# Seven-product blocks for the up and pooled-gate projections, and identity products ahead of the last sums

## The chip, the cores and the metric

One Trainium2 chip, one core. The metric is the device time of one execution in microseconds, lower is better. PE is TensorE's matmul queue, DVE VectorE, ACT ScalarE, POOL GpSimd and SP the engine that issues most DMAs. Everything is f32.

## The reference

One layer of a decoder step for 544 tokens (512 of a prompt, 8 sequences of 4) with 1024 channels. With `u = x * (1 + scale) + shift`:

```python
z, xbc, dt, q, k, v, ig, fg, og, up, gl = split(u @ w_in)
y_ssd  = rms_norm(ssd_scan(silu(causal_conv(xbc)), dt) * silu(z))   # chunks of 128 tokens
y_m    = head_norm(mlstm_scan(q, k, v, ig, fg)) * sigmoid(og)
y_pool = (trailing_mean(up) - up) @ pool_w * pool_scale             # windows 2, 4, 8, 16 by channel group
g      = sigmoid(gl + gate_b)                                       # three gates of 1024 channels
merged = g0 * (y_ssd @ w_br_ssd) + g1 * (y_m @ w_br_mlstm) + g2 * (y_pool @ w_br_pool)
x      = layer_norm(ALPHA * x + (1 + gate_a) * (merged @ w_out))
x      = layer_norm(ALPHA * x + (1 + gate_f) * moe(x))              # 16 experts, two per token
```

The states after the step (SSD, conv, mLSTM, pool) are outputs too.

## The kernel before

**Weight blocks.** All projections are cut into blocks of 256 output channels, (name, i), whose weights (1 MB each) pass through a ring of four buffers. `ORDER` is the order of the blocks on PE. SP loads a block when the fourth block before it is done.

**Two ways to compute a block.** A *dense* block is 32 calls of `mm` (8 input tiles, 2 output tiles, 2 halves of 272 tokens). A *fast* block (`FAST_BLOCKS`) halves channels, inputs and tokens and forms the block from seven products P1, p6, p7, p5, P2, Q4, p3 of four calls each, 28 in all (`fast_part`; its units are half products, 14 a block). For it POOL makes four sums of weight quarters (`sum_weights`, an `add` at L551), VectorE once makes four *forms* of the input, F5, F6, F7, F3 (`make_forms`), ScalarE copies P1 out of PSUM (`fast_keep`) and later the finished corner (`fast_c11`), and VectorE makes five sums from PSUM (`fast_second`, `fast_part3`, `fast_c22`, `fast_c21`, `fast_c12`). The next block's P1 waits for c11 of the one before. Fast before the change: z, xbc, qkvo, gate0, gate1, br1. Dense: up, gate2, br0, br2.

**Order of the stages.** Gate rows and the fast blocks of z and xbc, with the causal convolutions on VectorE. Then the SSD scan: eight steps (4 chunks, 2 groups). In each step PE has three small pieces (`ssd_in`, `ssd_mid`, `ssd_back`), and between them `fill(s, part)` puts a block in three parts: up 0 to 3 in steps 0 to 3, gate2 0 in step 4, `pool_linear` in step 5 (n 0 to 3, 4 and 5, 6 and 7), br2 0 in step 6, gate2 1 in step 7. Within a step VectorE prepares inputs and exponents, ScalarE takes the exponential, VectorE multiplies (`ssd_weights`, L1996), and only then can `ssd_mid` start. POOL computes the windows of one channel group at a time from the up output, in `pooled(0)` to `pooled(3)`; `pool_linear` waits for them by `pool_d`. After the scan come the sample sequences, with gate2 2, gate2 3 and br2 1 to 3 between their pieces; VectorE decays and updates the states (L2074, L2080). Then the qkvo blocks, the mLSTM scan, the br1 blocks with conditioning rows between them (`ada_block`, `ada_spread`, and `row_pieces` on VectorE, which frees their PSUM by `row_used`), the output projection, the experts, and the last sums: two rows per token come back by an indirect DMA (`back_got`), PE adds them with diagonal matrices for five chunks (L1397), VectorE adds the residual (`residual`), ScalarE takes the statistics and VectorE normalises.

Each engine's queue is in program order; all waits are semaphores written out by hand.

Of the kernel before, what the change touches and what calls it, by code (L numbers as in the profile page):

```python
# [86 lines left out]
FAST_BLOCKS = IN_BLOCKS + QKV_BLOCKS + SCAN_BLOCKS + BR1_BLOCKS  # L87
# [69 lines left out]
def program(nc, wstream, xT, cT, cst, vec, wgate, segm, wrt, wexp, ssd0, conv0, caug0, m0, pool0, pool_raw, xrows, rowv,  # L157
            y_out_rows, ssd_p, conv_p, cm_p, mm_p, pool_p, ssd_s, conv_s, cm_s, mm_s, pool_s, pool_old,
            u2rows, yrows, rowcopy):
    with ExitStack() as ctx:  # L160
# [66 lines left out]
        SQ = [G[:, i, :] for i in (0, 1, 4, 6)]  # L227
# [22 lines left out]
        in_forms = [proj[:, t:t + 2, :].rearrange("p a t -> p (a t)").rearrange("p (q t) -> p q t", q=4) for t in (20, 22, 24, 26)]  # L250
        four_tiles = lambda t: t.rearrange("p (q t) -> p q t", q=4)
        f7 = uT[:, 0:4, HALF:NT]
        qkv_forms = [four_tiles(work[:, 0:1088]), four_tiles(work[:, 2564:3652]), f7, four_tiles(work[:, 6656:7744])]
# [4 lines left out]
        late_sums = [shared[:, a:a + 512].rearrange("p (q n) -> p q n", q=4) for a in (0, 512, 1024)]  # L258
        br1_out = work[:, 0:2 * NT].rearrange("p (m t) -> p m t", m=2)
# [63 lines left out]
        def forms_of(name, i):  # L323

            if (name, i) in SCAN_BLOCKS:
                return scan_forms
            return {"qkvo": qkv_forms, "br1": br1_forms}.get(name, in_forms)

        def sums_of(name, i):

            return late_sums if (name, i) in SCAN_BLOCKS + BR1_BLOCKS else in_sums

        def out_tile(name, i, m):
# [5 lines left out]
            if name == "gate0":  # L339
                return gs[:, m, :]  # L340
            return proj[:, qkv_tile(2 * i) + m if name == "qkvo" and i < 12 else 2 * i - 12 + m if name == "qkvo"
                        else 20 + 2 * i + m if name == "gate1" else 12 + 2 * i + m, :]
# [181 lines left out]
        def _(pool):  # L524
# [28 lines left out]
            def sum_weights(name, i):  # L553

                b, n = AT[name, i], FAST[name, i]
                XT1, XT2, XT4 = sums_of(name, i)
                pool.wait_ge(w_loaded[b % RING], 16 * (b // RING))
                if n:
                    pool.wait_ge(group_done, after(*FAST_BLOCKS[n - 1], "p5"))
# [5 lines left out]
                if n:  # L565
                    pool.wait_ge(group_done, after(*FAST_BLOCKS[n - 1], "Q4"))
# [17 lines left out]

            pool.wait_ge(conv_pre, 13)
# [149 lines left out]
        def _(pe):  # L735
# [35 lines left out]
            def fast_part(name, i, x, first, last_):  # L771
# [7 lines left out]
                formed = {"z": 0, "xbc": 0, "br1": 11}.get(name, 8 if (name, i) in SCAN_BLOCKS else 4)  # L779
                for u in range(first, last_):  # L780
                    p, half = order[u // 2], u % 2
                    if half == 0:
# [13 lines left out]
                        elif p == "p7":  # L796
                            pe.wait_ge(weight_sums, WSUMS * n + 3)
                            pe.wait_ge(forms_ready, 8 if formed == 4 else formed + 3)
# [11 lines left out]
                        else:  # L810
                            pe.wait_ge(forms_ready, 11 if formed == 8 else formed + 4)
# [146 lines left out]
            def fill(s, part):  # L958
# [8 lines left out]
                if part == 0:  # L967
# [45 lines left out]
            dense_half("gate2", 2, uT, 0)  # L1013
# [4 lines left out]
            dense_half("gate2", 2, uT, 1)  # L1018
# [370 lines left out]
            pe.wait_ge(dg_ready, 10)  # L1389
            for c, (t0, L) in enumerate(CHUNKS):  # L1390
# [8 lines left out]
                last.then_inc(cmb_psum, 1)  # L1399

        @block.scalar
        def _(act):
# [106 lines left out]
            def gate_half(b, i):  # L1509

                n = 8 * MERGES.index(b) + i
                act.wait_ge(group_done, done(f"gate{b}", i // 2, i % 2))
                if n >= 2:
                    act.wait_ge(gate_used, n - 1)
# [1173 lines left out]
```

## Time and profile before

| what | us |
|---|---|
| median of 3 runs (lowest, highest) | 1346.94 (1345.51, 1347.34) |
| the profiled execution: its time, its span | 1347.89, 1345.7 |
| PE busy | 1256.1 (93%) |
| PE weight loads (beside the matmuls) | 911.0 (68%) |
| VectorE busy | 637.3 (47%) |
| GpSimd busy | 347.1 (26%) |
| ScalarE busy | 247.4 (18%) |

The span runs from the first to the last instruction. Times in the rows below are from its start. A row of a timeline has the start, the duration, the engine, the line of the kernel, the operation, what it writes and reads, and the number of instructions merged; in brackets stands the idle time of the engine before it and what ended it. One call of `mm` in f32 leaves two matmul records. Line L551 is `add`, L819 the products of fast blocks, L759 dense blocks, L1426 `fast_c11`, L1783 to L1812 the five sums.

### The profile page before, as it was taken

To read this page: it belongs to the slowest core of one execution; us is meant where nothing else is said; L and a number is where in the kernel's file an instruction comes from. 1 tells how busy PE (TensorE), PEld (TensorE's weight loads), DVE (VectorE), ACT (ScalarE), POOL (GpSimd) and SP (SyncE) were. 2 spreads that over 40 slices of the span, in tenths; PEclk is the share of its full clock that TensorE was granted. 3 is DMA by queue.
4 is the path that set the end of the run, shared out by engine and by line. 5 is a ranking of instruction groups with operands and counts; after the bars stand their busy time and mean duration, and the time that the engine had idled before them with its cause. 6 is when DMAs were issued, how large, how long until landed. Compare 5 with 4: busy or idle time off the path is not lost.

```text
span 1345.7 us, 15197 instructions
## 1 busy us (share of the span) xinstructions
PE 1256.1 (93%) x5860; PEld 911.0 (68%) x5860; DVE 637.3 (47%) x1158; ACT 247.4 (18%) x399; POOL 347.1 (26%) x350
## 2 busy tenths in 40 slices
PE   5989999999999999999999999998999989999954
PEld 2667888877877888888887777766668644444421
DVE  0768565555447132236566566563464581111117
ACT  1221221121111010012222222320100111111114
POOL 0434325980002243431111044441200010000020
PEclk9989999999999999999999999999999999999987
DMA  9711332122524212223122355548660546999933
GB/s 389 281 69 65 102 93 86 59 96 66 190 91 157 94 63 94 92 107 85 45 87 50 136 172 188 189 150 319 249 255 33 207 172 222 342 340 356 326 127 124
DMA packets 46615, 214.26 MB, mean 159 GB/s; under 512 B 5457, under 2 KB 19121, under 8 KB 32329
## 3 DMA queue, kind: packets, MB, share of 16 engines
q1 hardware_dynamic: 32720, 158.18, 32.8%
q0 software_dynamic: 13824, 55.13, 11.6%
q8 instruction: 46, 0.75, 0.2%
q14 instruction: 25, 0.20, 0.0%
HBM read 181.60 MB, written 32.05 MB: 159 GB/s over the span
## 4 chain that ended last, share of the span: by engine, by line
PE 76%; DVE 11%; DMA 9%; ACT 2%; issue 1%; POOL 0%; SPq 0%; DVEq 0%; ACTq 0%; POOLq 0%
PE PS L819 30%; PE PS L759 17%; PE PS L1339 5%; PE PS L1240 4%; DMA proj<-in_wexp 3%; PE PS L1357 3%; DMA ring<-in_wstream 2%; DMA ring<-in_wexp 2%; DMA G<-in_rowv 1%; PE PS L1184 1%; PE PS L923 1%; PE PS L954 1%; PE PS L837 1%; DVE proj L1907 1%; PE PS L1114 1%
## 5 line engine op out<-in xcount | busy, mean ns | idle before, releaser
L819 PE MATMUL PS<-uT,ring 128*128 128x272 f32 x736 | 185.7, 397 | 2.9 <-ACT merged L1426 2.9
L819 PEld LDWEIGHTS PS<-uT,ring 128*128 128x128 f32 x736 | 139.4, 191 | 34.2 <-issue 6.2
L759 PE MATMUL PS<-proj,ring 128*128 128x272 f32 x512 | 121.5, 393 | 1.6 <-ACT proj L1529 1.6
L759 PE MATMUL PS<-uT,ring 128*128 128x272 f32 x512 | 120.7, 393 | 0.0
L759 PEld LDWEIGHTS PS<-uT,ring 128*128 128x128 f32 x512 | 96.4, 190 | 23.9 <-issue 5.2
L759 PEld LDWEIGHTS PS<-proj,ring 128*128 128x128 f32 x512 | 96.3, 190 | 22.9 <-ACT proj L1529 2.1
L551 POOL TENSOR_TENSOR shared<-ring 128x512 f32<-128x512 f32 x16 | 20.4, 1275 | 225.2 <-PE PS L819 175.8
L819 PE MATMUL PS<-proj,ring 128*128 128x272 f32 x288 | 73.6, 401 | 3.2 <-DVE proj L1798 1.6
L1339 PE MATMUL PS<-proj,work 128*128 128x512 f32 x160 | 71.9, 603 | 4.2 <-DMA proj<-in_wexp 4.2
L551 POOL TENSOR_TENSOR work<-ring 128x512 f32<-128x512 f32 x22 | 29.5, 1341 | 168.5 <-PE PS L819 168.4
L819 PEld LDWEIGHTS PS<-proj,ring 128*128 128x128 f32 x288 | 55.1, 193 | 17.3 <-issue 6.0
L551 POOL TENSOR_TENSOR work<-work,ring 128x512 f32<-128x512 f32 x44 | 60.7, 1380 | 1.9 <-POOL ring L551 0.2
L2478 DVE TENSOR_TENSOR work<-work,PS 128x256 f32<-128x256 f32 x16 | 6.7, 422 | 112.5 <-ACT work L1701 111.4
L1240 PE MATMUL PS<-ring,merged 128*128 128x256 f32 x256 | 57.3, 381 | 0.0
L1339 PEld LDWEIGHTS PS<-proj,work 128*128 128x128 f32 x160 | 30.1, 194 | 39.5 <-issue 36.0
L707 POOL DMA_INDIRECT work<-u_rows,ridx x16 | 15.8, 989 | 150.6 <-PE PS L1330 125.1
L1240 PEld LDWEIGHTS PS<-ring,merged 128*128 128x128 f32 x256 | 47.9, 190 | 7.5 <-issue 1.3
L551 POOL TENSOR_TENSOR ring<-ring 128x512 f32<-128x512 f32 x38 | 51.6, 1357 | 0.0
L819 PE MATMUL PS<-G,shared 128*128 128x272 f32 x192 | 50.2, 401 | 0.0
L819 PE MATMUL PS<-work 128*128 128x272 f32 x192 | 47.9, 392 | 0.0
L551 POOL TENSOR_TENSOR shared<-shared,ring 128x512 f32<-128x512 f32 x32 | 44.1, 1378 | 1.3
L819 PE MATMUL PS<-uT,work 128*128 128x272 f32 x176 | 43.9, 392 | 0.0
(512 smaller groups left out, 2037.3 us busy)
## 6 DMA issues: line engine op xcount, KB each, us to landing
ring<-in_wstream SPq DMA_DIRECT2D x79, 1024.0 KB, 5.0
proj<-in_wexp SPq DMA_DIRECT2D x10, 3072.0 KB, 13.3
ring<-in_wexp SPq DMA_DIRECT2D x6, 3072.0 KB, 12.7
expert_rows<-proj SPq DMA_DIRECT2D x16, 512.0 KB, 13.2
proj<-in_caug POOLq DMA_DIRECT2D x10, 514.0 KB, 6.0
out_cm_s<-proj POOLq DMA_DIRECT2D x10, 514.0 KB, 6.9
proj<-in_wstream SPq DMA_DIRECT2D x4, 1024.0 KB, 9.6
expert_rows<-proj POOLq DMA_DIRECT2D x1, 4096.0 KB, 14.3
```

Source lines behind the costliest of these rows:

```text
L551: g_.tensor_tensor(dst, x, y, ALU.add).then_inc(weight_sums, 1)
L707: pool.indirect_dma_start(X3[b % NBUF], None, u2rows, bass.IndirectOffsetOnAxis(ap=ridx[:, b:b + 1], axis=0)).then_inc(x_got[b % NBUF], 16)
L759: last = mm(acc(mi)[:, h, :], wblk(b % RING, kt, mi), rhs[:, kt, h * HALF:(h + 1) * HALF], start=kt == 0, stop=kt == KT - 1)
L819: last = mm(PS[:, bank, 0:HALF], w[:, q, :], t[:, q, :], start=new and q == 0, stop=q == 3, skip_group_check=True)
L837: last = mm(PS[32 * j:32 * j + 32, ada_bank(n), 0:256], cTs[:, kt, :], (ahead(b) if b < RING else ring[:, b % RING, :])[:, kt * 256:(kt + ...
L923: last = mm(PS[:, 4, (h - 8 * g) * 64:(h - 8 * g + 1) * 64], Es[:, h * P:(h + 1) * P], xdt[:, h * 64:(h + 1) * 64], start=True, stop=True)
L954: last = mm(acc(n % 2)[:, h, :], ring[:, b0 % RING, (g * 2 + k) * 256 + m * P:(g * 2 + k) * 256 + m * P + P], upt[:, 2 * g + k, h * HALF:( ...
L1114: last = mm(PS[:, 4 + j, 0:257], qs[:, (2 * h + k) * P:(2 * h + k + 1) * P], CT[:, h, k, :], start=False, stop=k == 1)
L1184: mm(PS[:, 5 + m % 3, 0:257], km[32 * r:32 * r + 32, jh, k * P:(k + 1) * P], vs[32 * r:32 * r + 32, :], start=True, stop=True, tile_positi ...
L1240: last = mm(PS[:, 2 * (c % 2) + i // 2, i % 2 * 256:i % 2 * 256 + 256], merged[:, kt, t0:t0 + P], ring[:, b % RING, kt * 256:(kt + 1) * 25 ...
L1339: last = mm(PS[:, 2, :], XT3[b % NBUF][:, kt, :], E3[b % NBUF][:, kt * 512:(kt + 1) * 512], start=kt == 0, stop=kt == KT - 1)
L1357: last = mm(PS[:, 4 + n, :], HT3[b % NBUF][:, f * P:(f + 1) * P], E3[b % NBUF][:, 4096 + f * 1024 + n * 512:4096 + f * 1024 + (n + 1) * 51 ...
```

## The change

1. The up and gate2 blocks (`MID_BLOCKS`) become fast blocks. `fill` issues 8, 4 and 2 of their 14 units. POOL makes their weight sums between its other work (up 1 and 3 into `odd_sums`, the others into `late_sums`; each set waits for products of an earlier fast block), VectorE and ScalarE their evacuations.
2. All fast blocks after xbc and z use one set of forms, `scan_forms` in `G`. VectorE copies three of them there from `in_forms` behind (z, 3), once the stores of conv and the row copies have landed; F7 is now written in place over a quarter of `uT` at the start, behind the gate products. The forms that VectorE made ahead of the qkvo blocks and the copies among them go.
3. c11 of (xbc, 0) moves ahead of `row_exponentials` on ScalarE.
4. In the br1 stage one `row_pieces` moves ahead of the merging of the block before.
5. Before the last sums PE multiplies the identity 24 times with 512 columns of constants, into a bank that nobody reads, and the first chunk's sums are handed over by halves.

```diff
-FAST_BLOCKS = IN_BLOCKS + QKV_BLOCKS + SCAN_BLOCKS + BR1_BLOCKS
+MID_BLOCKS = [("up", i) for i in range(4)] + [("gate2", i) for i in range(4)]
+FAST_BLOCKS = IN_BLOCKS + MID_BLOCKS + QKV_BLOCKS + SCAN_BLOCKS + BR1_BLOCKS
...
@@ sum_weights (POOL) @@
+    before_ = FAST_BLOCKS[n - 2] if name == "up" and i > 1 else FAST_BLOCKS[n - 1]
+    if name == "up" and i < 2:
+        before_ = IN_BLOCKS[-1]
+        pool.wait_ge(group_done, after(*before_, "p3"))
     if n:
-        pool.wait_ge(group_done, after(*FAST_BLOCKS[n - 1], "p5"))
+        pool.wait_ge(group_done, after(*before_, "p5"))
...
@@ POOL, behind the conv stores @@
     pool.wait_ge(stored, n_stored[0])
+    pool.wait_ge(rows_copied, 48)
+    pool.wait_ge(tok_ready, 4)
+    sum_weights("up", 0)
+    sum_weights("up", 1)
...
@@ pooled(g) @@
-    pool.wait_ge(up_copied, 2 * g + 2)
+    pool.wait_ge(c11_out, FAST["up", g] + 1)
+    pool.wait_ge(sums_out, SUMS * (FAST["up", g] + 1))
...
     for g in range(4):
+        if g < 3:
+            sum_weights(*MID_BLOCKS[g + 2])
         pooled(g)
+    sum_weights("gate2", 1)
...
+    sum_weights("gate2", 2)
     for n in range(4):
+        if n == 2:
+            sum_weights("gate2", 3)
         pool.wait_ge(ssd_updone, n + 1)
...
@@ pool_linear (PE) @@
     if n0 == 0:
         wait_block(b0)
+        pe.wait_ge(c11_out, e + 1)
+        pe.wait_ge(sums_out, SUMS * e + 2)
...
@@ fill (PE) @@
-    if part == 0:
+    if name != "br2":
+        fast_part(name, i, rhs, *((0, 8), (8, 12), (12, FAST_UNITS))[part])
...
@@ PE, before the last sums @@
     pe.wait_ge(dg_ready, 10)
+    for _ in range(24):
+        mm(PS[:, 7, :], ident, C[:, 0:512], start=True, stop=True)
     for c, (t0, L) in enumerate(CHUNKS):
...
-    last.then_inc(cmb_psum, 1)
+        last.then_inc(cmb_psum, 1)
...
@@ ACT @@
     fast_keep("xbc", 0)
+    fast_c11("xbc", 0)
     row_exponentials()
     z_rest(1)
-    fast_c11("xbc", 0)
...
@@ ACT, step s of the scan, x = the block of the step (up 0 to 3, gate2 0, in step 7 gate2 1) @@
+    if x:
+        fast_keep(*x)
     act.wait_ge(ssd_seg, s + 1)
     do(nc.scalar.activation(e, e, ACT.Exp), ssd_exp)
+    if x:
+        fast_c11(*x)
...
@@ VectorE, make_forms @@
+    if x is uT:
+        dve.wait_ge(gates_psum, 1)
     do(v.tensor_tensor(F7, corner(x, 0, 1), corner(x, 0, 0), ALU.subtract), forms_ready)
...
     fast_third("z", 3)
+    dve.wait_ge(stored, 80)
+    dve.wait_ge(rows_copied, 48)
+    for k in (0, 1, 3):
+        do(v.tensor_copy(scan_forms[k], in_forms[k]), forms_ready)
...
@@ VectorE, step s of the scan @@
     ssd_inputs(s)
     ssd_exponents(s)
+    if 1 <= s <= 5:
+        fast_c12(*MID_BLOCKS[s - 1])
+    if x:
+        fast_second(*x)
     ssd_weights(s)
+    if x:
+        fast_part3(*x)
     ssd_results(s)
+    if x:
+        fast_c22(*x)
     ssd_finish(s)
+    if x:
+        fast_c21(*x)
...
@@ VectorE, sample states @@
     for n in range(4):
         sample_decay(n)
+        if n == 3:
+            fast_second("gate2", 3)
+            fast_part3("gate2", 3)
         sample_state(n)
...
-    F5, F6, F7, F3 = qkv_forms
-    do(v.tensor_tensor(F5, corner(uT, 0, 1), corner(uT, 1, 1), ALU.subtract), forms_ready)
-    do(v.tensor_tensor(F6, corner(uT, 0, 0), F5, ALU.subtract), forms_ready)
-    do(v.tensor_tensor(F3, corner(uT, 1, 0), F6, ALU.subtract), forms_ready)
...
@@ VectorE, br1 block i @@
     if i:
-        row_pieces(N_ADA_FIRST + 3 * i - 2)
         row_pieces(N_ADA_FIRST + 3 * i - 1)
...
+    if i < 3:
+        row_pieces(N_ADA_FIRST + 3 * i + 1)
     dve.wait_ge(c11_out, FAST["br1", i] + 1)
...
@@ VectorE, residual(0) @@
+    for n in range(2):
+        h = slice(512 * n, 512 * n + 512)
+        dve.wait_ge(cmb_psum, n + 1)
+        do(v.tensor_tensor(a[:, h], PS[0:L, n, :], gate[:, h], ALU.mult), cmb_g if n else dve_step)
+        do(v.scalar_tensor_tensor(r[:, h], r[:, h], ALPHA, a[:, h], ALU.mult, ALU.add), ln2_sum if n else dve_step)
```

ScalarE's squares move from `G` to `work`, since `G` now holds the forms.

## Rows read from the trace of the kernel before

**Rows 1.** Chain that ended last, SSD scan: start us, us, what
```profile
208.29 11.00 PE PS L759 x48
```

**Rows 2.** Timeline of VectorE, step 1 of the SSD scan
```profile
214.81 1.23 DVE L1996 TENSOR_TENSOR work<-work 128x1024 f32<-128x1024 f32 x1 [1.19 <-ACT work L1545]
```

**Rows 3.** Timeline of PE in the SSD scan
```profile
200.50 2.00 PE L923 MATMUL PS<-work 128*128 128x64 f32 x16 [0.77 <-DVE work L1996]
...
219.13 1.90 PE L923 MATMUL PS<-work 128*128 128x64 f32 x16
...
308.11 3.90 PE L954 MATMUL PS<-proj,ring 128*128 128x272 f32 x16 [1.24 <-ACTq L1532]
```

**Rows 4.** Timeline of GpSimd (POOL), 150 to 301 us
```profile
173.44 1.29 POOL L551 TENSOR_TENSOR work<-ring 128x512 f32<-128x512 f32 x1 [7.71 <-PE PS L819]
...
179.45 1.08 POOL L528 DMA_DIRECT2D out_conv_s<-merged  x1
213.26 0.74 POOL L528 DMA_DIRECT2D out_pool_p<-proj  x1 [32.72 <-ACT proj L1522]
...
231.48 0.82 POOL L528 DMA_DIRECT2D out_pool_p<-proj  x1 [2.65 <-ACT proj L1522]
...
251.21 0.79 POOL L528 DMA_DIRECT2D out_pool_p<-proj  x1 [0.61 <-POOL proj L627]
...
300.12 0.59 POOL L627 TENSOR_TENSOR proj<-merged,proj 128x32 f32<-128x32 f32 x2
```

**Rows 5.** Timeline of PE, 30 to 130 us
```profile
40.45 10.38 PE L872 MATMUL PS<-uT,gs 128*68 128x272 f32 x32 [2.33 <-DVE uT L1757]
...
94.74 3.96 PE L819 MATMUL PS<-uT,ring 128*128 128x272 f32 x8 [2.93 <-ACT merged L1426]
```

**Rows 6.** Timeline of ScalarE (ACT), 48 to 130 us
```profile
88.62 0.66 ACT L1463 ACTIVATE G<-G 16x544 f32<-16x544 f32 x1 [6.72 <-DVEq L1878]
...
94.22 0.38 ACT L1426 ACTIVATE merged<-PS 128x272 f32<-128x272 f32 x1
```

**Rows 7.** Timeline of VectorE, 48 to 193 us
```profile
48.71 2.24 DVE L1774 TENSOR_TENSOR proj<-uT 128x1088 f32<-128x1088 f32 x1
...
88.67 0.44 DVE L1790 TENSOR_TENSOR merged<-PS,merged 128x272 f32<-128x272 f32 x1
...
101.70 0.44 DVE L1783 TENSOR_TENSOR proj<-PS,proj 128x272 f32<-128x272 f32 x1 [7.76 <-PE PS L819]
...
106.83 1.55 DVE L1904 TENSOR_SCALAR proj<-merged,V 128x512 f32<-128x512 f32 x1
...
187.14 0.83 DVE L1955 COPY xs<-proj 128x1280 f32<-128x1280 f32 x1
...
192.96 0.69 DVE L1979 TENSOR_TENSOR work<-PS,tg 128x512 f32<-128x512 f32 x1 [0.78 <-ACT proj L1458]
```

**Rows 8.** DMA issues: queue, count, size, us from issue to landing
```profile
out_conv_s<-merged POOLq DMA_DIRECT2D x1, 192.0 KB, 14.3
```

**Rows 9.** Chain of work that ended last, at the end of the kernel
```profile
1291.95 3.71 PE PS L1357 x8
...
1308.91 5.50 PE PS L1397 x8
...
1314.43 1.24 DVE proj L2521
```

**Rows 10.** Stretch: us, busy time by engine (instructions), granted clock, DMA share, GB/s
```profile
1308.90:1312.00 3.10, 3.09 (x4) 1.49 (x5) 0.00 (x0) 0.00 (x0) 2.44 (x3) 0.50 0.93 342
```

**Rows 11.** Timeline of VectorE, the sample states
```profile
412.39 2.87 DVE L2074 TENSOR_TENSOR proj<-proj,exl 128x512 f32<-128x512 f32 x4
```

**Rows 12.** Timeline of PE, the (br1) blocks
```profile
928.95 0.67 PE L848 MATMUL PS<-G,C 128*128 128x256 f32 x2 [2.98 <-DVE gs L2313]
...
930.10 3.79 PE L819 MATMUL PS<-proj,ring 128*128 128x272 f32 x8
```

**Rows 13.** Timeline of PE, identity products already in the kernel (`busy(7, 2)`)
```profile
1082.08 6.28 PE L1261 MATMUL PS<-C 128*128 128x512 f32 x14
```

More of the change, by code:

```diff
@@ L226, in program @@
         no_rows = proj[:, 28:30, :].rearrange("p a t -> p (a t)")[:, 0:D]
-        SQ = [G[:, i, :] for i in (0, 1, 4, 6)]
+        SQ = [work[:, a:a + NT] for a in (0, 2048, 7168, 7712)]
+        inv_sd = work[:, 1028:1028 + NT]
         cpad = merged[:].rearrange("p a t -> p (a t)")
@@ L323, in forms_of @@
         def forms_of(name, i):
[L325 to L327 removed]
+            return {"z": in_forms, "xbc": in_forms, "br1": br1_forms}.get(name, scan_forms)
         def sums_of(name, i):
[L331 removed]
+            if (name, i) in IN_BLOCKS:
+                return in_sums
+            return odd_sums if name == "up" and i % 2 else late_sums
         def out_tile(name, i, m):
@@ L565, in sum_weights @@
                 if n:
-                    pool.wait_ge(group_done, after(*FAST_BLOCKS[n - 1], "Q4"))
+                    pool.wait_ge(group_done, after(*before_, "Q4"))
                 add(XT4, XT2, quarter(b, 1, 0))
@@ L778, in fast_part @@
                 wide = order is SERIES_WIDE
-                formed = {"z": 0, "xbc": 0, "br1": 11}.get(name, 8 if (name, i) in SCAN_BLOCKS else 4)
+                formed = {"z": 0, "xbc": 0, "br1": 7}.get(name, 4)
                 for u in range(first, last_):
@@ L1507, in _, with scan_sigmoids @@
             z_rest(3)
[L1509 to L1514, printed above, removed]
-                nc.scalar.activation(halves(gs[:, i % 2, :]), acc(i % 2), ACT.Sigmoid,
-                                     bias=vv("gate_b", 8 * b + i)).then_inc(gate_ready, 1)
-                act.wait_ge(gate_ready, n + 1)
-                act.sem_inc(acc_free[i % 2], 1)
-            def up_half(i):
-                act.wait_ge(group_done, done("up", i // 2, i % 2))
-                nc.scalar.copy(halves(upt[:, i, :]), acc(i % 2)).then_inc(up_copied, 1)
-                act.wait_ge(up_copied, i + 1)
-                act.sem_inc(acc_free[i % 2], 1)
+            def scan_sigmoids(name, i):
+                n = FAST[name, i]
+                act.wait_ge(c11_out, n + 1)
+                act.wait_ge(sums_out, SUMS * (n + 1))
+                for m in range(2):
+                    t = out_tile(name, i, m)
+                    if name == "qkvo":
+                        nc.scalar.activation(t, t, ACT.Sigmoid).then_inc(og_ready, 1)
+                    else:
+                        nc.scalar.activation(t, t, ACT.Sigmoid, bias=vv("gate_b", 8 * int(name[-1]) + 2 * i + m)).then_inc(gate_ready, 1)
             def pool_half(i):
@@ L2068, in _ @@
             do(v.tensor_tensor(ytok[0:L, :], ytok[0:L, :], banks(4, 2)[0:L, :], ALU.add), ssd_ytok)
+            fast_second("gate2", 2)
+            fast_part3("gate2", 2)
             def sample_decay(n):
```

98 lines of the change are left out of this document (47 added, 51 removed).

## Prediction

> **What bounds the kernel now.** I read the page's busy shares first, then the chain of work that ended last, then the list of what PE waited for, and last the timelines of each engine around each edited place. PE is busy 93% of the span, so the reader is to look for the places where PE's stream is the chain itself and for those where it stands still. In the SSD scan it is the chain: 48 matmul records run gapless in 11.00 us [rows 1], 0.229 us each. One call of `mm` leaves two records, so a call costs 0.458 us. Two other things have room there. VectorE and ScalarE, which prepare a step's weights, are ready early: VectorE's product ends at 214.81 + 1.23 = 216.04, and PE takes it at 219.13 [rows 2, 3], 3.1 us later. GpSimd's four `pooled` calls run from 213.26 to 300.71 [rows 4], and PE starts on the last one's result at 308.11 [rows 3], 7.4 us later. Both margins are smaller than what the change takes from PE there. Elsewhere PE waits at three places that the change touches: before 94.74 [rows 5], before 928.95 [rows 12], and before 1308.91, for rows from DRAM [rows 9].
>
> **The matmuls removed.** A dense block is 32 calls and a seven-product block 28 with the same columns. Eight blocks lose 4 calls each: 8 x 4 x 0.458 = 14.7 us, 1.83 a block. In a scan step the whole 1.83 falls in the third fill, between `ssd_in` of the next step and its `ssd_mid`; the first two fills keep their length.
>
> **The early move on ScalarE.** PE stood 2.93 us before 94.74 for ScalarE's c11 of (xbc, 0), which ended at 94.60, and then took 3.96 us for a product of 8 records that takes 1.83 elsewhere [rows 5, 6]. c11 needs VectorE's third part, done at 89.1 [rows 7]. Moved ahead, it lets PE go on without a gap. The exponentials, which took 88.62 to 94.22 together with the z activations [rows 6], now start after c11, near 90.2, and end at 95.8; one table load that had been hidden ahead of them may show, some 1.3 us more. So VectorE's `fast_second` of (xbc, 1), at 101.70 before [rows 7], comes at 96.3 to 97.9. From there VectorE's convolutions set the pace, so the gain is 3.8 to 5.4 us. F7, which now waits for the gate products (until 50.8 instead of starting at 48.71 [rows 5, 7]), delays VectorE by 0 to 2.1; I count 0.7 of it. I take 3.8.
>
> **The forms' copies and their wait.** VectorE now waits for five stores before it copies the forms. The last of them, conv_s, is issued at 179.45 and lands 14.3 us later, at 193.75 [rows 4, 8]. With the stage 3.8 earlier that is 189.9. VectorE comes there where the xs copy stood, 187.14 [rows 7] less 3.8, and so stands for 6.5 us; behind it wait the xs copies, the last two sums of (z, 3), ScalarE's last z activation and the whole of step 0. The three copies: 1280 elements took 0.83 [rows 7], so 1088 take 0.7, 2.2 together. GpSimd passes the same wait and starts eight weight additions of 1.28 [rows 4]; beside such an addition a VectorE operation of 512 elements took 1.55 [rows 7]. So the copies cost 0 to 3.8 more (three additions); I take 2. Then xs 1.1, two sums 0.9, the activation 0.8, and step 0 runs as before, 192.96 to 200.50 [rows 3, 7], 7.5. `ssd_mid(0)` comes at 189.9 + 2.2 + 2 + 1.1 + 0.9 + 0.8 + 7.5 = 204.4 (202.4 to 206.2), against 200.50: 3.9 later, although the stage before it is shorter.
>
> The Trainium skill, page "SBUF — State Buffer", section "Who interferes with whom", says that a VectorE copy in a two-port mode and a GpSimd instruction exclude each other, and that whichever starts second waits for the whole of the first. The 1.55 us above agrees. By this rule every copy could wait out an addition, and the sum would be 1.8 us larger than mine.
>
> **Each scan step.** VectorE gets five sums of 0.44 more per block. c21 stands ahead of a step's inputs (0.47); c12 and `fast_second` run while ScalarE takes the exponential; the other two fall into waits for PE. The margin of 3.1 shrinks by 1.83 and 0.47 to 0.8: it fits, barely. If that cover is gone, what lies beyond it goes onto PE's path at once.
>
> **GpSimd.** This is the largest term. `pooled(0)` now needs c12 of (up, 0), which is computed in step 1 just before the weights' product: 214.1 + 0.5 + 3.9 = 218.5, against 213.26. The four calls take 300.71 - 213.26 - 2.65 (idle) = 84.8 [rows 4]. The weight additions of (up, 3) and (gate2, 0) go between them on the same queue, 5.4 each (4 x 1.28 and issue). The second of them also waits for p5 of (up, 3), the block ahead of it in `FAST_BLOCKS`: three steps of 17.3 (18.6 [rows 3], 1.83 less, 0.5 more for the state product) after 204.4, and 5.4 into the step, so 261.7. In order: `pooled(0)` ends at 234.2, the additions at 239.6, `pooled(1)` (19.1) at 258.7, idle to 261.7, additions to 267.2, `pooled(2)` and `(3)` (49.5) at 316.7. PE would be at `pool_linear(6, 8)` at 308.11 - 5 x 1.83 + 3.9 = 302.8, and stands 13.9 us. It starts there 8.6 later than before. After a stand of 13.2 us at the end of the kernel the granted clock is 0.50 (1.2 GHz), and the first 8 records take 5.50 instead of 3.71 [rows 9, 10]; so 1.8 more here. Step 6 is 10.4 late.
>
> **The remaining pooled gates.** (gate2, 1) gives back 1.83. (gate2, 2) and (gate2, 3) give 3.67, less a new wait: p7 of (gate2, 3) needs a VectorE sum that stands behind four state updates, a merge and four decays (2.87 the four [rows 11]). With the updates taken like the decays and some 1.1 for merge and issue, VectorE needs 6.8 us from the update's products on, and PE comes after three products, 5.5: 1.3 lost, net 2.4. The bounds are 3.67 and 1. The QKV blocks start 10.4 - 1.8 - 2.4 = 6.2 late. Their own forms are dropped from VectorE; PE has no wait in those blocks that they could end, so this is worth nothing.
>
> **The (br1) blocks.** `row_pieces` one block earlier frees `ada_spread`: the wait of 2.98 before 928.95 goes, and the first product behind it falls from 3.79 to 1.83 [rows 12]: 4.9. The wait before it, for rows from DRAM, stays. 0 if the weights' arrival takes its place. Now 1.3 late.
>
> **The end.** `mm(PS, ident, C)` is in the kernel already: 7 calls, 14 records, 6.28 us [rows 13], 0.87 to 0.90 a call. 24 calls take some 20.8. They start when the last expert's products end, 1291.95 + 3.71 = 1295.7 [rows 9], since `dg_ready` is long done, and end at 1316.5. The rows they were to cover arrive for 1308.91. So the first sums start 7.6 late. They run at full rate (3.5 instead of 5.50), and VectorE's two operations of 1.24 [rows 9] need only half of their work behind the second half, 1.4: the first residual is done at 1316.5 + 3.5 + 1.4 = 1321.4 against 1316.9, 4.5 later. From there VectorE sets the pace as before.
>
> **Sum.** 10.4 - 1.8 - 2.4 - 4.9 + 4.5 = 5.8 us. The profiled execution's span of 1345.7 becomes 1351.5 and its time of 1347.89 becomes 1353.7. The median of the runs shown lies 0.95 below that execution's time, so I predict 1353.
>
> **Rivals.**
> A, the other side: GpSimd keeps up. If the last `pooled` ends before PE comes (302.8), the five blocks' 9.2 us stay, and the sum is -5.3 - 1.8 - 2.4 - 4.9 + 4.5 = -9.9: 1337. For it speaks the idle time in GpSimd's row (2.65), against it that two sets of additions stand between the calls. It decides from 310.9 on: an end of `pooled(3)` later than that makes the kernel slower. Chance 0.12.
> B: the identity products fit into the wait. Kept at full rate, the first sums start at 1308.91 and the first residual is done at 1313.8, 3.1 earlier: 7.6 less, -1.8, 1345. It needs 24 calls in 13.2 us, 0.55 each; a call takes 0.87 or more there [rows 13]. Chance 0.06. The Trainium skill, page "TensorE: Matmul & The Clock Gate", section "Why this matters for your kernels", advises against idle gaps between bursts of matmuls, because the clock then falls; the granted clock of 0.50 after the stand at the end agrees [rows 10], and by this rule alone the products would be a gain.
> C: the store wait does not bind, because conv_s lands earlier than 14.3 us. Then `ssd_mid(0)` comes near 197.2, all GpSimd work 7.2 earlier: -1.4, 1345.5. It decides at a landing of about 7 us. Chance 0.08.
> D: the margin of 0.8 in the steps is not enough. Some 1 us a step in steps 1 to 4 delays p5 of (up, 3) and the step 5: 1357. For it speaks that GpSimd's additions now run beside VectorE all through the scan. Chance 0.08.
>
> **How the numbers follow.** The forecast (GpSimd last at `pool_linear`, identity products too long) has 0.66. About 0.2% (2.7 us) is what a measurement of this kernel can tell from no change. Its own bounds are 2 us either way for the copies, 2 for the clock and up to 4.9 for (br1): 1348 to 1358. To hold 8 in 10 the range takes in B, C and D and leaves out most of A: 1343 to 1360. Slower: forecast and D, less a little of the forecast's lower end, 0.70. Same: that end and halves of B and C, 0.12. Faster: A and the other halves, 0.18.
>
> **What would show it.** Right: PE idle for over 8 us before `pool_linear(6, 8)`, ended by GpSimd's last subtraction; VectorE idle for 5 us or more before three copies near 190; no PE wait at (xbc, 1) nor at the second `ada_spread`; 48 identity records over more than 20 us at a granted clock of 1.00, with `back_got` done before their end. Wrong: a PE stream without a gap through step 5, identity records that end before 1309 on the old scale, or a conv store that lands before VectorE asks for it.

## The result, and the profile after

The changed kernel takes 1366.07 us (median of 4 runs, 1360.64 to 1370.31), the kernel before 1347.14 beside it (4 runs): a ratio of 1.0128, 95% interval 1.0103 to 1.0152. It is some 19 us slower; the forecast was slower by 6, and its range ended at 1360. The profiled execution took 1364.44 us, its span is 1362.6, 16.9 more than before, and this difference can be followed from place to place:

| Start of | before, us | after, us | difference | difference forecast |
|---|---|---|---|---|
| first `ssd_in` | 191.47 | 187.06 | -4.4 | -3.8 |
| `ssd_mid(0)` | 200.50 | 207.08 | +6.6 | +3.9 |
| `ssd_mid(3)` | 257.03 | 262.89 | +5.9 | -0.7 |
| `pool_linear(6, 8)` | 308.11 | 323.33 | +15.2 | +8.6 |
| (br2, 0) | 313.65 | 330.54 | +16.9 | +10.4 |
| first QKV block | 439.13 | 456.03 | +16.9 | +6.2 |
| first expert's products | 1100.08 | 1112.03 | +12.0 | +1.3 |
| end of the last expert's products | 1295.65 | 1308.18 | +12.5 | +1.3 |
| end of the first residual | 1316.92 | 1333.74 | +16.8 | +5.8 |

Every row has the sign of the forecast but `ssd_mid(3)`. Up to the entry of the scan, in (br1) and at the end the sizes hold to within 0.6 us. The 10.7 us that are missing lie between 189 and 456 us.

The timeline of PE in the changed kernel, at the places where its waits bear on the time (the bracket is the idle time before the instruction and what ended it; the last three rows are from the (br1) blocks):

```profile
187.06 0.60 PE L930 MATMUL PS<-C,proj 128*128 128x128 f32 x4
...
207.08 1.94 PE L941 MATMUL PS<-work 128*128 128x64 f32 x16
...
240.59 2.07 PE L837 MATMUL PS<-uT,ring 128*128 128x272 f32 x8 [1.76 <-DVE proj L1798]
242.99 2.00 PE L941 MATMUL PS<-work 128*128 128x64 f32 x16 [0.33 <-DVE work L2015]
...
260.24 2.07 PE L837 MATMUL PS<-uT,ring 128*128 128x272 f32 x8 [1.27 <-DVE proj L1798]
262.89 2.00 PE L941 MATMUL PS<-work 128*128 128x64 f32 x16 [0.57 <-DVE work L2015]
...
299.31 3.76 PE L977 MATMUL PS<-proj,ring 128*128 128x272 f32 x8 [4.74 <-DVE gs L1827]
...
323.33 5.57 PE L977 MATMUL PS<-proj,ring 128*128 128x272 f32 x16 [6.90 <-POOLq L640]
330.54 7.60 PE L777 MATMUL PS<-proj,ring 128*128 128x272 f32 x32 [1.64 <-ACT proj L1551]
...
431.09 2.60 PE L837 MATMUL PS<-uT,ring 128*128 128x272 f32 x8 [3.67 <-DVE gs L1798]
...
940.33 0.67 PE L866 MATMUL PS<-G,C 128*128 128x256 f32 x2 [1.12 <-DVE gs L2343]
...
942.35 0.70 PE L866 MATMUL PS<-G,C 128*128 128x256 f32 x2
...
943.53 2.10 PE L837 MATMUL PS<-proj,ring 128*128 128x272 f32 x8
```

In the kernel before, the third fill of a step was one gapless run [rows 1]. Now the third and the fourth step have two waits for VectorE each, and so the steps are hardly shorter than they were: from `ssd_mid(0)` to `ssd_mid(3)` 55.8 us instead of 56.5, where the forecast had three of 17.3. `pool_linear(6, 8)` waits 6.90 for GpSimd, and not the 13.9 of the forecast: PE itself comes there at 316.4 and not at 302.8. Of these 13.6 us, 6.6 are there at `ssd_mid(3)`; most of the rest is the wait of 4.74 before 299.31 in `pool_linear(0, 4)`, for c12 of (gate2, 0) on VectorE, and the 3.76 us that 8 records take behind it. That wait stands nowhere in the prediction. The wait of 3.67 inside (gate2, 3) is nearly three times the forecast one. The second `ada_spread` (942.35) lost its wait of 2.98 [rows 12], as forecast.

VectorE's timeline of the same execution:

```profile
189.82 5.24 DVE L1964 COPY G<-proj 128x1088 f32<-128x1088 f32 x3 [7.35 <-DMA out_conv_s<-merged]
...
196.28 1.84 DVE L1974 COPY xs<-proj 128x1280 f32<-128x1280 f32 x1
...
233.56 0.69 DVE L1998 TENSOR_TENSOR work<-PS,tg 128x512 f32<-128x512 f32 x1
234.29 1.92 DVE L1999 TENSOR_TENSOR work<-work,tg 128x512 f32<-128x512 f32 x1
...
240.69 2.25 DVE L2015 TENSOR_TENSOR work<-work 128x1024 f32<-128x1024 f32 x1 [0.24 <-ACT work L1574]
...
260.34 2.50 DVE L2015 TENSOR_TENSOR work<-work 128x1024 f32<-128x1024 f32 x1 [0.24 <-ACT work L1574]
...
409.82 2.87 DVE L2107 TENSOR_TENSOR proj<-proj,exl 128x512 f32<-128x512 f32 x4
...
417.01 6.81 DVE L2107 TENSOR_TENSOR proj<-proj,exl 128x512 f32<-128x512 f32 x4
```

The wait for conv_s is there and ends at 189.8, where the forecast had 189.9. But the three copies behind it take 5.24 (forecast 4.2) and the xs copy 1.84 (before 0.83, [rows 7]). The step's product takes 2.25 at 240.69 and 2.50 at 260.34 instead of 1.23 [rows 2], and four decays 6.81 instead of 2.87. What runs beside them is on GpSimd:

```profile
191.15 1.62 POOL L554 TENSOR_TENSOR shared<-shared,ring 128x512 f32<-128x512 f32 x1
...
233.29 2.37 POOL L636 TENSOR_TENSOR proj<-merged,proj 128x1024 f32<-128x1024 f32 x1
...
259.76 2.00 POOL L636 TENSOR_TENSOR proj<-merged,proj 128x1024 f32<-128x1024 f32 x1
...
268.65 1.29 POOL L554 TENSOR_TENSOR shared<-ring 128x512 f32<-128x512 f32 x1 [5.37 <-PE PS L837]
...
321.39 1.84 POOL L639 TENSOR_TENSOR proj<-merged,proj 128x32 f32<-128x32 f32 x2
...
418.32 1.60 POOL L554 TENSOR_TENSOR shared<-shared,ring 128x512 f32<-128x512 f32 x1
```

Line L554 is an addition, L636 the large subtraction of `pooled`. Not all that runs beside VectorE is additions. In the third step the product at 234.29 lies beside the subtraction of `pooled(0)`, the one at 240.69 beside additions of (up, 3). In the fourth step no addition runs: the product at 260.34 lies beside `pooled(1)`, which the additions had pushed back. `pooled` stretched VectorE before the change too, but there the margin covered it. In the third step of the kernel before the product took 2.02, and PE came 2.3 us after its end (at 237.65), not 3.1 us as in the step that the prediction read [rows 2]:

```profile
233.34 2.02 DVE L1996 TENSOR_TENSOR work<-work 128x1024 f32<-128x1024 f32 x1 [1.19 <-ACT work L1545]
```

The additions of (gate2, 0) wait 5.37 for p5 of (up, 3) at 268.65, 7 later than the forecast 261.7, and the last subtractions of `pooled(3)` end at 323.2 instead of 316.7: the whole 6.5 is this wait's lateness.

The end of the kernel, timeline of PE and VectorE, then the windows view of the identity products (length, busy time of five engines, granted clock, DMA share, GB/s):

```profile
1308.02 20.76 PE L1416 MATMUL PS<-C 128*128 128x512 f32 x48
1328.62 17.44 PE L1424 MATMUL PS<-proj,G 128*128 128x512 f32 x40
1330.54 0.69 DVE L2559 TENSOR_TENSOR proj<-PS,merged 128x512 f32<-128x512 f32 x1 [21.09 <-PE PS L1424]
...
1333.05 0.69 DVE L2560 SCALAR_TENSOR_TENSOR uT<-uT,proj 128x512 f32<-128x512 f32 x1
```

```profile
1308.10:1328.60 20.50, 20.50 (x49) 9.04 (x48) 1.22 (x1) 0.00 (x0) 9.22 (x10) 1.00 0.69 244
```

48 records take 20.76 us (forecast 20.8), and PE has no wait left there that the rows' arrival ends. The first residual ends 25.6 us after the last expert's products, against 21.3 before: 4.3 lost (forecast 4.5).

### The profile page after: what moved, and what is told of

Its sections match the earlier page's. It is cut to its first block, busy times and chain, and to the rows that moved or that the text cites. A ratio compares the mean times of both kernels' runs of the same rounds, so it can differ in the third digit from the quotient of the medians.

```text
span 1362.6 us, 15317 instructions
## 1 busy us (share of the span) xinstructions
PE 1266.3 (93%) x5844; PEld 908.6 (67%) x5844; DVE 671.3 (49%) x1196; ACT 245.6 (18%) x405; POOL 393.4 (29%) x382
## 4 chain that ended last, share of the span: by engine, by line
PE 67%; DVE 15%; DMA 10%; POOL 5%; issue 2%; ACT 1%; SPq 0%; DVEq 0%; POOLq 0%; ACTq 0%
PE PS L837 33%; PE PS L777 8%; PE PS L1364 5%; PE PS L1265 4%; DMA proj<-in_wexp 4%; DMA ring<-in_wstream 4%; PE PS L1382 3%; DMA ring<-in_wexp 2%; PE PS L1416 2%; PE PS L1209 1%; DMA out_conv_s<-merged 1%; POOL merged L622 1%; POOL shared L554 1%; DVE proj L1922 1%; PE PS L941 1%
## 5 line engine op out<-in xcount | busy, mean ns | idle before, releaser
L837 PE MATMUL PS<-uT,ring 128*128 128x272 f32 x1008 | 255.2, 398 | 11.2 <-DVE proj L1798 4.1
L837 PEld LDWEIGHTS PS<-uT,ring 128*128 128x128 f32 x1008 | 191.5, 192 | 57.1 <-issue 14.6
L554 POOL TENSOR_TENSOR shared<-ring 128x512 f32<-128x512 f32 x34 | 45.2, 1330 | 346.6 <-PE PS L837 302.2
L837 PE MATMUL PS<-G,shared 128*128 128x272 f32 x480 | 124.2, 401 | 3.6 <-POOL shared L554 3.6
L837 PEld LDWEIGHTS PS<-G,shared 128*128 128x128 f32 x480 | 90.4, 192 | 29.0 <-issue 7.7
L554 POOL TENSOR_TENSOR shared<-shared,ring 128x512 f32<-128x512 f32 x68 | 93.9, 1380 | 2.7
L837 PE MATMUL PS<-G,ring 128*128 128x272 f32 x256 | 64.2, 394 | 2.9 <-DVE gs L1813 2.9
L554 POOL TENSOR_TENSOR ring<-ring 128x512 f32<-128x512 f32 x46 | 62.3, 1354 | 0.0
L837 PE MATMUL PS<-uT,shared 128*128 128x272 f32 x240 | 61.0, 394 | 0.0
L837 PEld LDWEIGHTS PS<-G,ring 128*128 128x128 f32 x256 | 47.9, 190 | 13.8 <-issue 4.5
L837 PEld LDWEIGHTS PS<-uT,shared 128*128 128x128 f32 x240 | 45.3, 190 | 10.3 <-issue 1.3
L1364 PE MATMUL PS<-ring,work 128*128 128x512 f32 x96 | 42.5, 596 | 0.9 <-DMA ring<-in_wexp 0.8
```

The lines of the kernel that those rows point to most:

```text
L554: g_.tensor_tensor(dst, x, y, ALU.add).then_inc(weight_sums, 1)
L837: last = mm(PS[:, bank, 0:HALF], w[:, q, :], t[:, q, :], start=new and q == 0, stop=q == 3, skip_group_check=True)
L1364: last = mm(PS[:, 2, :], XT3[b % NBUF][:, kt, :], E3[b % NBUF][:, kt * 512:(kt + 1) * 512], start=kt == 0, stop=kt == KT - 1)
```

## The experiments

The theory after this result: the mechanisms were right, and what was under-priced is VectorE beside GpSimd's new additions. Rivals: VectorE's own five new sums a block are what makes the steps late, with or without GpSimd; the conv_s wait alone is the loss, and the rest follows from it; the identity products cost what they do for another reason than their length. Ratios are against the kernel before, run on the same chip. Where the stage that an edit touches can be measured in the trace, that number decides, since the total varies by several us from run to run.

**The side edits, alone on the kernel before.**

```
             fast_keep("xbc", 0)
+            fast_c11("xbc", 0)
             row_exponentials()
             z_rest(1)
-            fast_c11("xbc", 0)
```

> The kernel before with one edit: c11 of (xbc, 0) ahead of the row exponentials on ScalarE. By the prediction's own term PE no longer stands 2.93 us before its fourth product of (xbc, 0), and the scan's entry comes 3.8 to 5.4 us earlier than in the kernel before: 1347 - 4.5, about 1342.5. If the rest of the scan absorbs an earlier entry (a later wait takes its place), the entry moves by 4 and the time by less than 1.

1344.62 us, ratio 0.9974 (0.995 to 0.9999). The entry comes at 187.77, 3.7 earlier than before; the wait moved to 117.63, for VectorE, and is now 3.05. Of the 3.7, about 1 was there ahead of the edit's place: the product at 89.73 before starts at 88.68 here. Counted from that product the entry gains some 2.7. This is less sure than it looks: in the run with 14 identity products below, where this early part is the kernel before's, the entry came at 187.60 (0.9 of it there at 88.85). There PE stood 2.93 for c11 as well, but the granted clock stayed up. Timeline of PE, first in the c11 run, then in the run with 14 products:

```profile
117.63 3.08 PE L819 MATMUL PS<-proj,ring 128*128 128x272 f32 x8 [3.05 <-DVE merged L1798]
```

```profile
93.85 2.07 PE L819 MATMUL PS<-uT,ring 128*128 128x272 f32 x8 [2.93 <-ACT merged L1428]
```

The windows view at 96 us, of the kernel before and of the run with 14 products:

```profile
96.00:100.00 4.00, 4.00 (x10) 2.95 (x10) 0.00 (x0) 0.39 (x1) 0.00 (x0) 0.50 0.00 0
```

```profile
96.00:100.00 4.00, 4.00 (x19) 3.33 (x18) 2.06 (x5) 0.35 (x1) 0.00 (x0) 1.00 0.00 0
```

So the early c11 saves some 2.7 in an execution where the clock falls behind that wait, and nothing in one where it doesn't. The clock fell there in three of the four traced executions without the edit (8 records in 3.96, 3.97 and 3.96). That VectorE's convolutions set the pace behind it is read from the wait at 117.63 and was not tested by itself.

```
                 if i:
-                    row_pieces(N_ADA_FIRST + 3 * i - 2)
                     row_pieces(N_ADA_FIRST + 3 * i - 1)
...
+                if i < 3:
+                    row_pieces(N_ADA_FIRST + 3 * i + 1)
```

> The kernel before with one edit: row_pieces of the next (br1) block right behind the block's last sums. By the prediction's term the wait of 2.98 us before the second adaLN product and the slow product behind it go, 4.9 us: 1342. If the weights' arrival takes the place of the wait, 1346.5 to 1347.

1345.58 us, 0.9981 (0.9957 to 1.0005); the interval takes in no change, so the stage has to tell. The wait of 2.98 is gone. From the first mLSTM step (595.31) to the weights' wait behind the (br1) blocks (990.65) the run takes 395.3 us against 398.2 (594.05 to 992.20): 2.8 gained; PE still waits 1.61 for the weights there (2.28 before), and the clock fell at 927.8, behind the wait of 1.95 that is left. Another fall of the clock, at 1070, took 2.6 back in this execution. In the changed kernel the stretch from the first mLSTM step to the first expert is 4.9 us shorter than before (501.1 against 506.0).

```
             pe.wait_ge(dg_ready, 10)
+            for _ in range(24):
+                mm(PS[:, 7, :], ident, C[:, 0:512], start=True, stop=True)
...
-                last.then_inc(cmb_psum, 1)
+                    last.then_inc(cmb_psum, 1)
```

and VectorE's residual of chunk 0 by halves, as in the change.

> The kernel before with the end of the changed kernel alone: 24 identity products ahead of the last sums, and the first chunk combined by halves. If the products are too long for the wait (20.8 us in 13.3), the first residual comes 4.5 later: 1351.5. If they fit or are dropped in favour of the sums, or the warm clock is worth more than they cost: 1345 or less.

> As the run before it, with 14 identity products in place of 24. 14 x 0.865 = 12.1 us fit into the wait of 13.3, so the first sums should start when their rows arrive, at 1308.9, run in 3.5 instead of 5.5 us, and the first residual be done near 1314.0 instead of 1316.9: 1344. If a clock that is up does not shorten the first sums, only the halves help, 1.1 us: 1346.

24: 1355.2 us, 1.0047 (1.0029 to 1.0065). 14: 1344.86, 0.9975 (0.9955 to 0.9995). PE with 24, then PE and VectorE with 14:

```profile
1299.67 20.87 PE L1391 MATMUL PS<-C 128*128 128x512 f32 x48 [1.09 <-issue]
```

```profile
1298.04 12.29 PE L1391 MATMUL PS<-C 128*128 128x512 f32 x28 [1.11 <-issue]
1310.16 17.44 PE L1399 MATMUL PS<-proj,G 128*128 128x512 f32 x40
...
1314.59 0.73 DVE L2531 SCALAR_TENSOR_TENSOR uT<-uT,proj 128x512 f32<-128x512 f32 x1
```

From the last expert's products (1296.94) to the first residual (1315.32) 18.4 us with 14, 21.3 before, 26.9 with 24: -2.9, as expected, and +5.6, of which 1.1 is a gap ahead of the products that the changed kernel doesn't have and that stays unexplained. Both runs hand the first chunk over by halves, so the number of products decides between them. Of the 2.9 that 14 win, 1.9 is in the sums, whose 40 records take 17.44 instead of 19.33; the rest is put down to the halves, which no run has alone.

**The changed kernel with one edit each.**

```
-            for _ in range(24):
+            for _ in range(14):
```

> The changed kernel with 14 identity products in place of 24. In the kernel before, 14 in place of 24 brought the first residual 7.8 us nearer to the last expert's products. The same is expected here: 1366 - 7.8, about 1358. If the loss at the end has another cause than the products' length, nothing changes.

1355.58 us, 1.005 (1.0023 to 1.0076). The first sums start 11.9 us after the last expert's products instead of 20.4, 8.6 less. (The two runs above differ by 8.5 at the first residual, and not by 7.8.)

```
             sum_weights("gate2", 2)
+            sum_weights("gate2", 3)
             for n in range(4):
-                if n == 2:
-                    sum_weights("gate2", 3)
```

> The changed kernel, with GpSimd's weight additions for (gate2, 3) moved ahead of the loop over the sample states' stores, so that they run before VectorE's decays and not beside the third set of them. If these additions slow VectorE (four decays in 6.8 us instead of 2.9, so PE stands 3.7 before the fourth product of (gate2, 3) and then runs at the lower clock), the wait goes and the QKV blocks start about 5.5 earlier: 1360.5. If the wait comes from the place that the sums have in VectorE's order, as the prediction had it, 1.3 to 3.7 of it stay: 1364 to 1366.

1359.13 us, 1.0084 (1.0047 to 1.0121). Timelines of VectorE and PE:

```profile
403.75 3.71 DVE L2106 TENSOR_TENSOR proj<-proj,exl 128x512 f32<-128x512 f32 x4
...
425.33 2.87 DVE L2106 TENSOR_TENSOR proj<-proj,exl 128x512 f32<-128x512 f32 x4
```

```profile
428.82 2.07 PE L836 MATMUL PS<-uT,ring 128*128 128x272 f32 x8 [1.68 <-DVE gs L1797]
```

Only the first set of decays still has one addition beside it (at 403.45), and takes 3.71; the other three take 2.87. PE's wait shrinks from 3.67 to 1.68, the clock stays up, and (br2, 3) starts 3.6 nearer to (br2, 0). Both expectations held in part: the 1.7 that stay are VectorE's order (1.3 in the prediction), the rest were the additions.

```
-                before_ = FAST_BLOCKS[n - 2] if name == "up" and i > 1 else FAST_BLOCKS[n - 1]
+                before_ = FAST_BLOCKS[n - 2] if (name == "up" and i > 1) or (name, i) == ("gate2", 0) else FAST_BLOCKS[n - 1]
```

> The changed kernel, with GpSimd's additions for (gate2, 0) waiting for the products of (up, 2), whose tiles they reuse, and not for those of (up, 3). GpSimd then doesn't stand 5.4 us at 263.3. If the order of GpSimd's queue alone sets pool_linear(6, 8), it starts 5.4 earlier, near 318, and the time is 1360.5. If the additions, which then run beside the fourth step, slow VectorE there, 2 of it or more are given back: 1362.5 to 1364.

1358.63 us, 1.0087 (1.006 to 1.0114). GpSimd, then PE:

```profile
264.81 1.27 POOL L554 TENSOR_TENSOR shared<-ring 128x512 f32<-128x512 f32 x1 [0.24 <-POOL proj L639]
```

```profile
298.40 3.96 PE L977 MATMUL PS<-proj,ring 128*128 128x272 f32 x8 [3.99 <-DVE gs L1827]
...
319.00 3.90 PE L977 MATMUL PS<-proj,ring 128*128 128x272 f32 x16 [1.24 <-ACTq L1554]
```

GpSimd no longer stands, the wait of 6.9 is gone, and (br2, 0) starts at 324.54 instead of 330.54. The additions cost nothing that shows in their new place: `ssd_mid(4)` follows `ssd_mid(3)` after 18.0 us instead of 19.4. Still PE stands 3.99 for c12 of (gate2, 0) and then runs at the lower clock, so (br2, 0) is 10.9 later than in the kernel before.

```
-            store(conv_p, tail[:, :, 0:3])
-            store(conv_s, tail[:, :, 3:35])
+            pool.dma_start(conv_p, tail[:, :, 0:3]).then_inc(up_copied, 16)
+            pool.dma_start(conv_s, tail[:, :, 3:35]).then_inc(up_copied, 16)
...
             sum_weights("up", 1)
+            pool.wait_ge(up_copied, 32)
...
-            dve.wait_ge(stored, 80)
+            dve.wait_ge(stored, 48)
```

> The changed kernel, with the two convolution stores counted on a semaphore of their own, so that VectorE's form copies wait for the three earlier stores only, and GpSimd waits for the convolution stores behind the additions of (up, 0) and (up, 1). If the wait for conv_s is what holds the scan's entry, the first ssd_mid comes at 197 to 199 instead of 207.2 (relative to the end of the z blocks), all of GpSimd's work and pool_linear follow, and the time is 8 to 10 lower: 1357. If additions beside the first step cost VectorE as much as the store did, less than 4 is gained: 1362 or more.

1355.36 us, 1.0044 (1.0019 to 1.0069). VectorE, then PE:

```profile
182.82 2.25 DVE L1965 COPY G<-proj 128x1088 f32<-128x1088 f32 x3
```

```profile
197.41 1.94 PE L942 MATMUL PS<-work 128*128 128x64 f32 x16
...
313.63 5.53 PE L978 MATMUL PS<-proj,ring 128*128 128x272 f32 x16 [6.89 <-POOLq L641]
```

The copies run alone in 2.25, as the prediction had priced them, and the 9.7 that `ssd_mid(0)` gains arrive undiminished at (br2, 0), 320.80. But the wait of 6.89 and the waits in the steps are as before: the store is one cause, not the one from which the others follow.

```
             def add(dst, x, y):
+                if thin[0]:
+                    dst, x, y = dst[:, :, 0:2], x[:, :, 0:2], y[:, :, 0:2]
...
+                thin[0] = (name, i) in MID_BLOCKS[2:]
```

> The changed kernel, with GpSimd's weight additions of (up, 2), (up, 3) and the four (gate2) blocks done on 2 of their 128 columns; the products of these blocks then read sums of an earlier block, so this kernel leaves out that part of the computation. Everything else, VectorE's new sums and the order of the queues too, stands. If the additions are what makes VectorE late in the third and fourth step, PE's waits there (1.76 and 0.33, 1.27 and 0.57) go; if VectorE's own five new sums a block do it, they stay. If the additions between the calls are what makes the last pooled call late, the wait of 6.9 before pool_linear(6, 8) goes, and the wait of 3.67 in (gate2, 3) shrinks to 1.7: br2 starts 15 to 18 us earlier than in the changed kernel and the time is 1343 to 1349.

1352.05 us, 1.0034 (1.0014 to 1.0053). PE's timeline:

```profile
240.13 2.07 PE L842 MATMUL PS<-uT,ring 128*128 128x272 f32 x8 [0.78 <-DVE proj L1803]
...
316.99 5.44 PE L982 MATMUL PS<-proj,ring 128*128 128x272 f32 x16 [3.63 <-POOLq L645]
```

Of the four waits in the third and fourth step, 0.78 us of one are left. From `ssd_mid(0)` to `ssd_mid(3)` it takes 52.05 us, where the prediction had 51.9. So VectorE's own sums do fit into these steps, and their rival falls there: the additions are what breaks the steps, beside VectorE in the third and by pushing `pooled(1)` back in the fourth, where it begins 3.9 earlier here. The last 0.78 come from `pooled(0)`, whose subtraction still stretches one product to 1.91. The wait before `pool_linear(6, 8)` is only halved: the four `pooled` calls still start late and still wait for (up, 3). PE's wait for c12 of (gate2, 0) stays too, 4.71; it hangs mainly on c12's place in VectorE's order, as the last run below shows. So (br2, 0) comes 6.5 earlier, not 15 to 18, and the time misses the range expected.

**The versions built from this.** The four edits on the changed kernel together, and the three side edits on the kernel before (14 products):

> The changed kernel with four edits together: 14 identity products, the additions of (gate2, 3) ahead of the stores, those of (gate2, 0) waiting for (up, 2) only, and the form copies not waiting for the convolution stores. In the single runs the stages that they touch came 8.6, 3.6, 6.0 and 9.7 us shorter. If these add, 1366 - 28 = 1338, some 10 below the kernel before. If one bound hides another (GpSimd's calls end later than the PE stream wherever the entry moves), 5 to 10 of it stay: 1343 to 1348.

> The kernel before, all dense blocks kept, with the three side edits together: the early c11, the early row pieces, and the end by halves with 14 identity products. Single runs gave 0 to 3.7, 2.8 and 2.9 us in their stages. If they add, 1348 - 6 to 9: 1339 to 1342. It tells how much of what the mended changed kernel gains comes from the eight blocks by seven products.

The mended change: 1336.45 us, 0.9922 (0.9895 to 0.9949), 1338 expected. The kernel before with the side edits: 1342.22, 0.9959 (0.9942 to 0.9976), at the upper end of what was expected. The two intervals just meet, so what the eight blocks bring is read from the stages. GpSimd, then PE, in the mended change:

```profile
211.64 0.75 POOL L531 DMA_DIRECT2D out_pool_p<-proj  x1 [4.15 <-DVE proj L1798]
...
307.53 1.45 POOL L554 TENSOR_TENSOR shared<-ring 128x512 f32<-128x512 f32 x1 [0.24 <-POOL proj L640]
```

```profile
307.44 3.90 PE L977 MATMUL PS<-proj,ring 128*128 128x272 f32 x16 [1.24 <-POOLq L641]
```

(br2, 0) starts at 312.98 here and at 312.09 with all blocks dense: five blocks with 4 calls fewer each give nothing at that place, for GpSimd is busy from 211.6 to 307.3 with hardly a gap, and PE, after its wait of 3.99 for c12 of (gate2, 0), arrives with it. What the blocks do give comes behind it: from (br2, 0) to the first mLSTM step 276.8 us against 280.4.

The last try was for that bound:

```
+                if 1 <= s <= 5:
+                    fast_c12(*MID_BLOCKS[s - 1])
                 ssd_inputs(s)
                 ssd_exponents(s)
-                if 1 <= s <= 5:
-                    fast_c12(*MID_BLOCKS[s - 1])
```

> The mended changed kernel of the run before, with each block's c12 on VectorE ahead of the next step's inputs and no longer behind its exponentials. GpSimd is busy without a gap from 211.6, when c12 of (up, 0) is done, until 307.3, just as PE asks for the last pooled gate; c12 would come 3.9 us earlier there, and at (gate2, 0) PE's wait of 3.99 and the low clock behind it (8 records in 3.97, 16 in 5.76) would shrink to about 1. If GpSimd's queue and this wait are the next bounds, br2 starts 3 to 4 us earlier than in the run before: 1333. If VectorE's inputs, now 0.5 later in each step, are what PE waits for, the waits of 1.75 and 1.28 in the third and fourth step grow by 0.5 each, and the time stays within 1 of 1336.5.

1338.89 us, 0.9962 (0.9946 to 0.9978). PE, then VectorE:

```profile
215.89 2.00 PE L941 MATMUL PS<-work 128*128 128x64 f32 x16 [1.51 <-DVE work L2015]
...
252.50 3.03 PE L837 MATMUL PS<-uT,ring 128*128 128x272 f32 x8 [2.03 <-DVE proj L1798]
...
287.32 2.07 PE L977 MATMUL PS<-proj,ring 128*128 128x272 f32 x8 [0.33 <-DVE gs L1827]
```

```profile
212.88 2.96 DVE L2015 TENSOR_TENSOR work<-work 128x1024 f32<-128x1024 f32 x1 [0.72 <-ACT work L1574]
```

`pooled(0)` starts 3.9 earlier and the wait at `pool_linear` shrinks to 0.33, as expected. But the earlier `pooled(0)` now falls on the second step's product, which takes 2.96 instead of 1.23; `ssd_mid(4)` comes at 274.73 instead of 270.87, and (br2, 0) at 313.36 instead of 312.98. Neither expectation held as written. br2 is no earlier, and the time is no lower (beside the kernel before, 0.9962 against 0.9922); but what stretches VectorE is `pooled(0)` on the product, not the 0.5 us by which the inputs are later. What an earlier `pooled` gains PE at `pool_linear` it costs VectorE in the steps.

## Why the prediction was right in sign and wrong in size

**What held.** The chain through `pooled` to `pool_linear(6, 8)`, the wait for conv_s (189.8, forecast 189.9; partly luck, for the store was issued 4.4 earlier and not 3.8, and landed after 14.8 and not 14.3), the lower clock behind PE's stand (5.57 instead of 3.90 for 16 records [rows 3]: 1.7, forecast 1.8), 1.83 a block where nothing waits ((gate2, 1) and (gate2, 2)), the (br1) wait (4.9 in the changed kernel, 2.8 in the run of that edit alone) and the identity products (20.76, and 4.3 for the first residual). The early c11 gave 4.4 in the profiled pair (forecast 3.8); as the runs show, it needs the clock to fall in the execution before, and is no sure gain.

**The step that failed** is "Each scan step", with its "it fits, barely", and the same price in two other terms. The prediction had the row of 1.55 for a VectorE operation of 512 elements beside a GpSimd addition [rows 7], and rival D named the additions, but it entered the sum only as 2 us at the copies, and not at all in the steps and the decays. The margin of 3.1 was read from a step without GpSimd beside the product; in the third step of the same trace it was 2.3, with the product at 2.02 beside `pooled`. Less the forecast's 1.83 and 0.47 that leaves nothing, where the prediction had 0.8.
- The copies and xs: 5.24 and 3.0 with xsC (1.14 and 1.84), instead of 4.2 and 1.1. `ssd_mid(0)` is 2.7 later than forecast. Without GpSimd beside them the copies took 2.25.
- The steps: 55.8 instead of 51.9 for three, so p5 of (up, 3) releases GpSimd at 268.65 instead of 261.7, and `pooled(3)` ends 6.5 later. With thin additions 52.05. These two make the term of step 6 16.9 instead of 10.4.
- (gate2, 3): a wait of 3.67 instead of 1.3, and the lower clock behind it (2.60 for the next 8 records, 2.09 for the update instead of 1.14): the term of (gate2, 2) and (gate2, 3) is +1.8 instead of -2.4. With the additions moved the wait is 1.68.

6.5 and 4.2 are the 10.7 that were missing. The sum was also made with the forecast steps where the rival's were the likelier: the margin of 0.8 a step was smaller than one such collision (1.0 to 1.3 us at 234.29, 240.69 and 260.34).

A second step failed without showing in the sum: that PE would be at `pool_linear(6, 8)` at 302.8 and stand 13.9 us. It came at 316.4 and stood 6.90, less than the 8 that the prediction named as a sign of being right, since the steps were longer and the wait for c12 of (gate2, 0) was not priced. So a faster GpSimd alone could give back some 7 us there (the 6.90, less the 1.24 that PE waits for ScalarE there anyway [rows 3], and 1.7 of the lower clock); the run with the (up, 2) wait gained 6.0.

**The rivals.** A, that GpSimd keeps up, didn't happen. In the run with the (up, 2) wait it does keep up, and yet A's time doesn't come, since PE is late by itself. B fell (20.76 us don't fit into 13). C fell: the store binds, 9.7 us. D happened, with 1.3 us a step, and `pooled`'s own operations took part in it.

**Where the expected gain went.** Of 14.7 us of matmuls, 9.2 are in the five blocks ahead of `pool_linear(6, 8)`, and there GpSimd's time and the stretches that it and VectorE give each other decide, in the mended version too.

## What to carry to other kernels

Work that is moved to an idle engine is paid for twice when its operations stretch those of the engine that feeds the critical one: price each operation beside it by the row that shows the pair overlapping, and compare the margin with one such collision, not with the sum of the operations alone. Read a margin from every step that the change touches, and not from one. What the added work pushes back collides at a new place, as `pooled(1)` did. A wait on "the block before" should be a wait on the last user of the same tile: here that difference was 6 us, and a wait on the count of all stores instead of those that matter 9.7. Filler that keeps a clock up has to be shorter than the gap it fills: 24 products lost 4 to 6 us where 14, with the first sums handed over by halves, won 2.9.

## What the runs showed of the hardware

VectorE's copies within SBUF and its operations with both inputs there stretch beside GpSimd's additions and subtractions, and those with an input in PSUM don't: at 233.56 the product that reads PSUM took 0.69 beside a GpSimd subtraction, the next one of the same size, from SBUF alone, 1.92 instead of 0.69. It goes both ways: an addition of 1.27 took 1.6 to 2.3 with such VectorE operations beside it. The Trainium skill, page "SBUF — State Buffer", section "Who interferes with whom", says that a VectorE instruction with two SBUF inputs contends with a GpSimd instruction that reads SBUF, and one with at most one SBUF input outside the two-port modes doesn't; these rows agree. The prediction used the part of that section on copies, and missed that products and decays fall under it too.

The granted clock behind a wait is not a fixed price: after the same wait of 2.93 for c11 PE ran 8 records in 3.96 in one execution [rows 5] and in 2.07 in another, with 0.50 and 1.00 granted in the same 4 us, and the entry of the scan, counted from these products, came 3.0 earlier in the second. In the run of the row pieces the clock fell behind a wait of 1.95, and again behind one of 0.54. A gain that rests on such a fall of the clock is to be counted with its chance.
